# Four layer norms by halves on two engines, with gain and bias moved to feature columns, and the rows of x finished between heads

## What was changed

The old helper stays, as `norm_turn_and_route`, for the norm behind cross attention. The first norms of both layers use a new `norm_and_turn`, and the third norms become the end of the expert loop's own stage (`NormedFeatures` in layer 0, `NormedRows` in layer 1). In the first three of these, `x` gets only the normed rows, one half by VectorE and one by ScalarE; the turned features get gain and bias as per-partition scalars while they are copied to `hT`, four blocks of 128 by each engine. The gain and the bias of the rows of `x` itself follow later (`gain_rows`): on VectorE between the heads of cross attention, and on GpSimd while the heads of the mixer of layer 1 are projected. In the last norm three of four halves are scaled by a product with a diagonal matrix that is added to the bias in PSUM, and copied out by ScalarE; the fourth stays on VectorE. The last combine signals each token tile. The columns of gain and bias are loaded once, at the start of the second block.

```diff
+class LayerNorm:
+
+    BY_DVE = (4, 5, 6, 7)
+
+    def __init__(self, k, x, source, hT, which, c, eps=1e-5):
+        self.k, self.x, self.source, self.hT, self.which, self.eps = k, x, source, hT, which, eps
+        self.st = k.sb("ln_stats", [P, NT, 2, 6], ctx=c)
+        self.mv = k.sb("ln_mean_var", [P, NT, 2], ctx=c)
+        self.rs = k.sb("ln_rstd", [P, NT, 1], ctx=c)
+        self.shift = k.sb("ln_shift", [P, NT, 1], ctx=c)
+
...
+    def stats(self, tt, j):
+        k = self.k
+        k.nc.vector.bn_stats(self.st[:, tt, j, :], self.source(tt, j)).then_inc(k.half_summed.up(), 1)
+
+    def variance(self, dve, tt):
+        k, v = self.k, self.k.nc.vector
+        dve.wait_ge(k.half_summed.sem, k.half_summed.count)
+        k.v(v.bn_aggr(self.mv[:, tt, :], self.st[:, tt, :, :].rearrange("p a b -> p (a b)")))
+        v.tensor_scalar(self.rs[:, tt, :], self.mv[:, tt, 1:2], self.eps, None, ALU.add).then_inc(k.shift_ready.up(), 1)
+
+    def root(self, act, tt):
+        k = self.k
+        act.wait_ge(k.shift_ready.sem, k.shift_ready.at(tt + 1))
+        k.nc.scalar.activation(self.rs[:, tt, :], self.rs[:, tt, :], ACT.Sqrt).then_inc(k.norms_rooted.up(), 1)
+
+    def inverse(self, dve, tt):
+        k = self.k
+        dve.wait_ge(k.norms_rooted.sem, k.norms_rooted.at(tt + 1))
+        k.v(k.nc.vector.reciprocal(self.rs[:, tt, :], self.rs[:, tt, :]))
+
+    def factors(self, dve, tt):
+        k = self.k
+        self.inverse(dve, tt)
+        k.nc.vector.scalar_tensor_tensor(out=self.shift[:, tt, :], in0=self.mv[:, tt, 0:1], scalar=-1.0,
+                                         in1=self.rs[:, tt, :], op0=ALU.mult,
+                                         op1=ALU.mult).then_inc(k.row_factors.up(), 1)
+
+    def normed_dve(self, tt):
+        k = self.k
+        k.nc.vector.tensor_scalar(self.half(tt, 0), self.source(tt, 0), self.mv[:, tt, 0:1], self.rs[:, tt, :],
+                                  ALU.subtract, ALU.mult).then_inc(k.rows_normed.up(), 1)
+
+    def normed_act(self, act, tt):
+        k = self.k
+        act.wait_ge(k.row_factors.sem, k.row_factors.at(tt + 1))
+        k.nc.scalar.activation(self.half(tt, 1), self.source(tt, 1), ACT.Identity, bias=self.shift[:, tt, :],
+                               scale=self.rs[:, tt, :]).then_inc(k.rows_scaled.up(), 1)
+
+    def turned(self, pe, tt):
+        k = self.k
+        for j, done in enumerate((k.rows_normed, k.rows_scaled)):
+            pe.wait_ge(done.sem, done.at(tt + 1))
+            for n in range(4):
+                ch = 4 * j + n
+                last = k.nc.tensor.transpose(k.ps[:, 4 + 2 * tt + j, n * P:(n + 1) * P],
+                                             self.x[:, tt, ch * P:(ch + 1) * P], k.ident)
+            last.then_inc(k.rows_turned.up(), 1)
+
+    def feature(self, eng, tt, ch):
+        k, (n, layer) = self.k, self.which
+        eng.wait_ge(k.rows_turned.sem, k.rows_turned.at(2 * tt + ch // 4 + 1))
+        src = k.ps[:, 4 + 2 * tt + ch // 4, ch % 4 * P:(ch % 4 + 1) * P]
+        dst = self.hT[:, ch, tt * P:(tt + 1) * P]
+        gain, bias = (k.norm_cols[:, i:i + 1] for i in (((2 * (n - 1) + m) * 2 + layer) * DC + ch for m in range(2)))
+        if eng is k.nc.scalar:
+            eng.activation(dst, src, ACT.Identity, bias=bias, scale=gain).then_inc(k.act_evacuated.up(), 1)
+        else:
+            eng.tensor_scalar(dst, src, gain, bias, ALU.mult, ALU.add).then_inc(k.dve_evacuated.up(), 1)
+
...
+def gain_rows(k, x, gb, eng, halves=range(2 * NT)):
+
+    for i in halves:
+        j = i % 2
+        half = x[:, i // 2, j * 512:(j + 1) * 512]
+        for m, op in enumerate((ALU.mult, ALU.add)):
+            eng.tensor_tensor(half, half, gb[:, m, j * 512:(j + 1) * 512], op).then_inc(k.rows_gained.up(), 1)
+            eng.wait_ge(k.rows_gained.sem, k.rows_gained.count)
+
+def norm_and_turn(k, x, loads, products, hT, which):
...
+        norm = LayerNorm(k, x, lambda tt, j: k.ps[:, 3, :] if (tt, j) == (1, 1) else half_of(tt, j), hT, which, c)
...
+                keep_busy(k, 7, 2)
+                nc.tensor.matmul(k.ps[:, 3, :], k.alpha_ident, half_of(1, 1), start=True, stop=False,
+                                 skip_group_check=True)
+                for n in range(4):
+                    projected(n, (0, 1)).then_inc(k.products.up(), 1)
+                for n in range(4, 8):
+                    last = projected(n, (0,))
+                last.then_inc(k.products.up(), 1)
+                for n in range(4, 8):
+                    if n == 7:
+                        norm.turned(pe, 0)
+                    last = projected(n, (1,))
+                last.then_inc(k.products.up(), 1)
+                keep_busy(k, 7, 8)
+                norm.turned(pe, 1)
+                keep_busy(k, 3, 5)
...
+                for tt in range(NT):
+                    norm.root(act, tt)
+                    norm.normed_act(act, tt)
+                    norm.features_act(act, tt)
...
+                def summed(tt, j):
+                    dve.wait_ge(k.products.sem, k.products.at(done[tt, j]))
+                    if (tt, j) != (1, 1):
+                        k.v(v.scalar_tensor_tensor(out=half_of(tt, j), in0=half_of(tt, j), scalar=ALPHA,
+                                                   in1=k.ps[:, 2 * tt + j, :], op0=ALU.mult, op1=ALU.add))
+                    norm.stats(tt, j)
+
+                for n in range(8):
+                    if n < 4:
+                        parts.input_low(dve, n)
+                    if n == 7:
+                        summed(0, 0)
+                    parts.weight_low(dve, n)
+                summed(1, 0)
+                for tt in range(NT):
+                    summed(tt, 1)
+                    norm.variance(dve, tt)
+                    norm.factors(dve, tt)
+                    norm.normed_dve(tt)
+                    norm.features_dve(dve, tt)
...
-def attention(k, heads, pairs_out, squares_out=None, gain=None):
+def attention(k, heads, pairs_out, squares_out=None, gain=None, beside=None):
...
                     if 0 <= i - LAG < H:
                         copied(i - LAG)
+                    if beside and i < H:
+                        beside(i)
...
+            @block.gpsimd
+            def _(pool):
+                beside()
...
-            mla_heads(k, hT, t0, ones, trig, swap[:, :], mask, q_T, k_T, v)
+            mla_heads(k, hT, t0, ones, trig, swap[:, :], mask, q_T, k_T, v, lambda: gain_rows(k, x, gb, k.nc.gpsimd))
...
-        norm_and_turn(k, x, gb, loads, (outT, t0 + 4), hT)
+        norm_and_turn(k, x, loads, (outT, t0 + 4), hT, (1, 1))
...
+                      lambda h: outT[:, 2 * h:2 * h + 2, :].rearrange("p a b -> p (a b)"),
+                      beside=lambda i: gain_rows(k, x, gb, nc.vector, (i,)))
+        norm_turn_and_route(k, x, gb, loads, (outT, t0 + 2), hT, logits)
 
...
-            main_windows(k, x, first, bufs, rows_T, key_rows, gate_rows, keys, starts, late)
-        norm_and_turn(k, x, gb, [], None, hT_out, out)
+            main_windows(k, x, first, bufs, rows_T, key_rows, gate_rows, keys, starts, late,
+                         NormedFeatures(k, x, hT_out, (3, layer), c2) if out is None else NormedRows(k, x, gb, out,
+                                                                                              rows_T[:, 0, 0:NT * P], c2))
...
+class NormedFeatures:
...
+    def tensor(self, pe):
+        keep_busy(self.k, TURN_BANK, 12)
+        self.norm.turned(pe, 0)
+        keep_busy(self.k, TURN_BANK, 12)
+        self.norm.turned(pe, 1)
+        keep_busy(self.k, 3, 5)
+
+    def vector(self, dve):
+        k, norm = self.k, self.norm
+        dve.wait_ge(k.products.sem, k.products.at(NE))
+        for j in range(2):
+            norm.stats(0, j)
+        norm.variance(dve, 0)
+        dve.wait_ge(k.products.sem, k.products.at(NE + 1))
+        norm.stats(1, 0)
+        norm.factors(dve, 0)
+        norm.normed_dve(0)
+        norm.stats(1, 1)
+        norm.variance(dve, 1)
+        norm.features_dve(dve, 0)
+        norm.factors(dve, 1)
+        norm.normed_dve(1)
+        norm.features_dve(dve, 1)
+
...
+class NormedRows:
+
+    SPREAD = ((0, 0), (0, 1), (1, 0))
+
...
+    def sync(self, sp):
+        k, x, out = self.k, self.x, self.out
+        sp.wait_ge(k.rows_scaled.sem, k.rows_scaled.at(2))
+        sp.dma_start(out[:, 0, :], x[:, 0, :]).then_inc(k.rows_stored_out.up(16), 16)
+        sp.wait_ge(k.rows_normed.sem, k.rows_normed.at(1))
+        sp.dma_start(out[:, 1, 512:1024], x[:, 1, 512:1024]).then_inc(k.rows_stored_out.up(16), 16)
+        sp.wait_ge(k.rows_scaled.sem, k.rows_scaled.at(3))
+        sp.dma_start(out[:, 1, 0:512], x[:, 1, 0:512]).then_inc(k.rows_stored_out.up(16), 16)
+        sp.wait_ge(k.rows_stored_out.sem, k.rows_stored_out.at(16 * 3))
+
+    def pool(self, pool):
+        k = self.k
+        pool.wait_ge(k.window_ready.sem, k.window_ready.at(NE - 1))
+        for tt in range(NT):
```

(207 more changed lines are left out.)

49 lines of the change are left out of this document (21 added, 28 removed).

## What the kernel has to compute

```python
def _standardize(x, eps):
    mu = jnp.mean(x, -1, keepdims=True)
    var = jnp.mean(jnp.square(x - mu), -1, keepdims=True)
    return (x - mu) * lax.rsqrt(var + eps)

def layer_norm(x, g, b, eps=LN_EPS):
    return _standardize(x, eps) * g + b

...
for layer in range(2):
    y = mixer_ab(x, ...) if layer == 0 else mla(x, ...)
    x = layer_norm(x * DN_ALPHA + y, ln1_g[layer], ln1_b[layer])
    x = layer_norm(x * DN_ALPHA + mem_cross_attention(x, mem, ...), ln2_g[layer], ln2_b[layer])
    x = layer_norm(x * DN_ALPHA + hier_moe(x, ...), ln3_g[layer], ln3_b[layer])
```

## The kernel as it stood

| what | us |
|---|---|
| median of 3 runs | 2334.06 (2330.12 to 2335.75) |
| profiled execution, its own time | 2329.59 |
| its span in the trace | 2327.8 |
| busy: TensorE | 2034.7 (87%) |
| busy: VectorE | 1000.5 (43%) |
| busy: ScalarE | 621.3 (27%) |
| busy: GpSimd | 415.9 (18%) |

### Its profile

How to read it: one execution, slowest core, us unless ns; L and a number is a source line. 1 busy time by engine, 2 the same in 40 slices (tenths; PEclk the granted TensorE clock), 3 DMA queues, 4 the chain that set the end, 5 groups by cost and what they waited for, 6 DMA issues and landing times. The chain is left out here.

```text
span 2327.8 us, 34563 instructions
## 1 busy us (share of the span) xinstructions
PE 2034.7 (87%) x13844; PEld 1205.0 (52%) x13844; DVE 1000.5 (43%) x2320; ACT 621.3 (27%) x1566; POOL 415.9 (18%) x402
## 2 busy tenths in 40 slices
PE   8999776677777768999999999989999999989997
PEld 7865323233333213887765555444678755545443
DVE  5448866666565643358551111111475721111112
ACT  5344443343343432324320000000263400000000
POOL 3034434443334430020000000000020000000000
PEclk9999888798989967999999999999999999999999
DMA  8158999999999997314569999999635689999996
GB/s 301 41 218 343 418 419 416 417 417 418 415 416 419 415 420 287 138 40 155 180 257 415 428 426 426 428 427 426 257 117 200 227 335 426 427 427 426 427 426 267
DMA packets 130340, 784.90 MB, mean 337 GB/s; under 512 B 14320, under 2 KB 25200, under 8 KB 63088
## 3 DMA queue, kind: packets, MB, share of 16 engines
q1 hardware_dynamic: 89408, 503.45, 53.6%
q0 software_dynamic: 36864, 268.45, 28.0%
q10 hardware_dynamic: 3904, 10.72, 1.3%
HBM read 777.34 MB, written 5.24 MB: 336 GB/s over the span
## 5 line engine op out<-in xcount | busy, mean ns | idle before, releaser
L501 PE MATMUL banks<-weight_ring,window_rows_T 128*64 128x256 f32 x2688 | 308.3, 384 | 31.4 <-DMA weight_ring<-in_moe_w_up 16.7
L1642 PE MATMUL banks<-weights_then_pairs,row_gates 64*64 64x512 f32 x1352 | 206.5, 702 | 122.2 <-ACT row_gates L1633 122.1
L3495 DVE COPY expert_hidden_T<-banks 128x256 f32<-128x256 f32 x64 | 27.2, 425 | 665.1 <-PE banks L3238 665.1
L501 PEld LDWEIGHTS banks<-weight_ring,window_rows_T 128*64 128x64 f32 x2688 | 199.6, 138 | 149.9 <-issue 44.5
L1617 DVE SCALAR_TENSOR_TENSOR weights_then_pairs<-weights_then_pairs,h_rows 128x1024 f32<-128x1024 f32 x169 | 206.6, 1223 | 163.5 <-DMA weights_then_pairs<-in_peer_rows,row_index 157.3
L1607 POOL DMA_INDIRECT weights_then_pairs<-in_peer_rows,row_index x169 | 191.9, 1136 | 257.8 <-PE banks L1642 234.3
L3461 ACT ACTIVATE expert_outputs<-banks 128x512 f32<-128x512 f32 x64 | 38.2, 597 | 603.3 <-PE banks L501 603.3
L3394 POOL COPY window_rows_T<-sorted_rows_T 128x512 f32 x62 | 38.1, 614 | 822.8 <-PE banks L501 754.1
L1642 PEld LDWEIGHTS banks<-weights_then_pairs,row_gates 64*64 64x64 f32 x1352 | 45.3, 144 | 256.2 <-issue 255.6
L1642 PE MATMUL banks<-row_pairs,row_gates 64*64 64x512 f32 x696 | 112.4, 738 | 60.5 <-ACT row_gates L1633 60.5
L1625 ACT ACTIVATE row_dots_squashed<-row_dots 128x1 f32<-128x1 f32 x256 | 51.7, 202 | 371.2 <-DVE weights_then_pairs L1617 249.3
(11 more groups left out here) (489 smaller groups left out, 3278.2 us busy)
## 6 DMA issues: line engine op xcount, KB each, us to landing
weight_ring<-in_moe_w_gate SPq DMA_DIRECT2D x44, 2048.0 KB, 26.4
weight_ring<-in_moe_w_up SPq DMA_DIRECT2D x42, 2048.0 KB, 31.3
weight_ring<-in_moe_w_down SPq DMA_DIRECT2D x24, 2048.0 KB, 32.6
more_weight_slots<-in_moe_w_up SPq DMA_DIRECT2D x20, 2048.0 KB, 28.4
more_weight_slots<-in_moe_w_down SPq DMA_DIRECT2D x20, 2048.0 KB, 28.4
gain_bias_h_T<-in_moe_w_gate SPq DMA_DIRECT2D x20, 2048.0 KB, 29.9
sixth_weight_slot<-in_moe_w_down SPq DMA_DIRECT2D x20, 2048.0 KB, 29.6
weight_ring<-in_xa_wkv SPq DMA_DIRECT2D x8, 2048.0 KB, 29.0
```

The source lines that it names most:

```text
L501: return k.nc.tensor.matmul(out, lhsT, rhs, start=start, stop=stop)
L1642: last = k.nc.tensor.matmul(k.ps[places, 2 * tt + half, :], self.gate[tokens, b, :], self.pairs[j % PAIR_BUFFERS][tokens, D + half * 512:D ...
L3495: nc.vector.tensor_copy(b.hid_T[:, e % 2, :, :].rearrange("p m n -> p (m n)"), k.ps[:, TURN_BANK, 0:2 * P]).then_inc(k.turned_copied.up(), 1)
```

## Timing with the edit

New time over old: 1.0029, so close to no change.

| what | before | after |
|---|---|---|
| median, us (runs) | 2333.74 (10) | 2340.93 (10) |
| ratio, 95% interval | | 1.0029 (1.0021 to 1.0038) |
| profiled execution: time, span, us | 2329.59, 2327.8 | 2338.18, 2336.3 |

The account below looks back on a forecast made before the run. One chain of barrier-ended stages, each bound by its last-finishing engine. Tails -2 - 2.4 - 1 and cross attentions +6.6 give about +1 us: 2335 us, no change beyond 0.3% (0.71), range 2328 to 2341 us.

Parts of the forecast that it names:

- The way to a slower kernel that was named: All eight finishing passes lengthen both cross attentions (11 us) while the tails return 3 us: 2342 us; chance of slower 0.19.
- Tails behind the expert loops: Norms behind both expert loops: earlier statistics and fewer or split VectorE passes save 2.4 us (first loop) and 2 us (last).
- Tails ahead of cross attention: First norms of both layers: an addition of 0.7 us saved, 1 us of transposes added; 0.5 us gained on each.
- Cross attention: Row finishing on VectorE between heads delays the second head's copy by 4.2 us, about 1 us idle: some 3.3 us longer each.

## Looking back

### Why the range held, and which steps of the prediction missed

**Main cause.** The kernel became 7 us slower (ratio 1.0029, 1.0021 to 1.0038) because finishing the rows of x on VectorE between the heads stretched both cross attentions by about 5 us each, and a table of gain and bias columns, put ahead of three weight slots, slowed the weight stream of both expert loops, while the four shorter norm tails returned only 6 us. With the finishing alone taken out, the kernel took 2330.67 us (ratio 0.9993), so it costs 8.4 us of medians. The table alone, unread, made the kernel before 1.0020 times as long (1.0009 to 1.0032), 4.7 us. No run has the tails alone, but with both of these taken off they are what is left: 0.9993 less 0.0020 is 0.9973, 6 us gained, and the marks of the traces add up to 2.5 + 1.9 + 2 x 0.8 = 6.0.

**What was forecast.** 2335 us, no change beyond 0.3%, range 2328 to 2341. The median, 2340.93, lies at the upper edge of the range. That it lies inside is in part luck: the sum of gains and losses gave +1 us where +7 were measured, one loss was too small in it and one was missing, and the range held because it had been drawn some 6 us to either side, for the 5.6 us by which runs of before spread. The way to a slower kernel that was named, all eight finishing passes of both attentions (11 us) lengthening them while the tails return 3 us, is not what happened: the passes' queue lengthened each attention by 2.8 us, and the tails returned 6.

**Tails behind the expert loops: right.** 2.4 us were put on the third norm of layer 0 and 2 on that of layer 1; the traces give 2.5 and 1.9. Statistics did begin 1.16 us sooner behind the combine, and VectorE's last pass ended 2.9 us sooner behind it, of which ScalarE's copy and the third store took about 1 us back; the sum had 1.3 us for these and for the row factors.

**Tails ahead of cross attention: right, a little small.** 0.5 us each was forecast, 0.8 measured. In layer 0 the last copy did end 0.4 us sooner within its stage, after four column copies that take 1.37 us together and with the transposes ahead of the last product, as counted; another 0.4 us came from a shorter barrier, from 0.7 us behind the last copy to 0.3, which the sum did not hold.

**Cross attention: right mechanism, term too small.** The forecast was 3.3 us an attention, VectorE's queue ahead of the second head's copy. That queue is there: with TensorE kept busy meanwhile, so that its clock stayed at 1.00, an attention grew by 2.8 us (19.58 to 22.35). It is 0.5 us less than forecast because VectorE had idled 0.43 and 1.05 us ahead of that copy, not about 1 us in all. The missed part is what the wait does to TensorE: it pauses up to 2.51 us between turnings, the granted clock falls to a mean of 0.75 and 0.65, and the 16 value products behind it take 5.45 us instead of 3.62. With small products in the pauses they took 3.62 again, and the kernel 1.0012 times the time of before. That is 2.2 us an attention that the sum did not hold. The Trainium skill, in "TensorE: Matmul & The Clock Gate" (section "HAM oscillation — how this bites in real kernels"), describes a wait between groups of matmuls, there for a DMA, behind which the next group starts at the lower clock. The trace agrees, with 0.65 in the stretch behind the pauses. Without the finishing the fall is not sure: of eight attentions in four traces three lost the clock for 3.4 us and took 21.0 to 21.3 us instead of 19.58. With it, and without the small products, all six in three traces did, for 3.4 to 6.8 us, and took 23.8 to 25.0.

**Weight stream: not seen.** The sum held the loops constant, since the change leaves their work as it was. But they end when the DMA stream ends, and a new tile of 384 bytes moved three of the nine weight slots, the buffers into which the weights are streamed, from a multiple of 256 bytes to 128 bytes past one. The stream fell from 427 to 424 GB/s, 2.3 us for every 160 MB of a loop's 201. That it is the place in SBUF and not the table in device memory is shown: with the same table and a tile of 256 bytes the DMA packets were those of before (9293 of 13433 8 KB packets at 309 ns, 9287 of 13377 before) and the kernel took 1.0006 times as long as before; with all nine slots at a multiple of 256 nearly every 8 KB packet took 309 ns and the kernel 0.9970 times as long. The Trainium skill, in "DMA: Bandwidth & Descriptors" (section "How a descriptor splits into AXI transactions"), says that a descriptor which does not start at a multiple of 256 bytes has its first transaction start at the boundary below, with bytes that are fetched and not used. The traces agree in sign, for the place that is written, with 313 ns against 309 in the median; no run here shows the transactions themselves.

**What stays open.** How much 128 bytes past a multiple cost against 224 was not tried; packets into slots that did not move slowed as well, since 16 KB packets of 611 ns fell from 62% to 10% of all while few of them go to the three moved slots (22 of the 128 tiles that come in such packets). So the slower packets follow from where the slots start, but not slot by slot, and how is open. So are the 3.5 us that the first block gained when all nine slots were aligned. Why the clock falls in some executions of the kernel before and not in others was not tried either.

### What to carry to other kernels

Work put into an engine's idle time costs whatever waits behind it, and then what that wait does to the next engine: here 2.8 us of queue brought 2.2 us of slower TensorE clock. In a stage bound by the DMA stream, look up the start addresses of the stream's buffers whenever a tile is added ahead of them: a small tile of the wrong size cost 4.7 us here, and with all nine slots at a multiple of 256 bytes the kernel was 8.6 us faster than with three, about 4 us of it in the loops. A table in a trace of which packets took how long finds such a loss sooner than busy shares, which stood at full in every version.

### What the hardware showed that was not expected

- The times of DMA packets depend on where the stream's SBUF buffers start: with all nine weight slots at a multiple of 256 bytes, 13506 of 13566 8 KB packets took 309 ns; with none, 3471 of 13582, nearly all the others 311 to 324. The stream ran at 429 against 424 GB/s. Three slots at a multiple of 512 bytes gave the packets that the same three gave 256 bytes past one (9293 of 13433 and 9287 of 13377 at 309 ns).
- GpSimd's finishing of x in the mixer of layer 1 (eight passes, 10.3 us busy) slowed VectorE beside it, and cost nothing in the end: the first squares took 1.44 and 0.74 us where they took 0.42 without it, and 0.42 again once GpSimd was done, yet both marks around that mixer moved by the same 3.5 us.

```profile
1661.38 10.82 POOL L888 TENSOR_TENSOR x<-x,gain_bias_h_T 128x512 f32<-128x512 f32 x8 [52.65 <-POOLq L395]
...
1665.53 1.44 DVE L2994 TENSOR_TENSOR mla_squares<-mla_low_T 128x256 f32<-128x256 f32 x1 [4.06 <-ACT mla_low_T L2949]
```
